# A hybrid sparse-attention decoder block on eight cores: the attention units of 768 and 1024 keys of the first four heads change places

## The chip, the cores and the metric

The kernel runs as one program on all eight cores of one Trainium2 chip. Each core computes 128 of the 1024 sequence rows, from its own copy of the inputs, and no core waits for another. The metric is the device time in microseconds of the slowest core.

## The reference

One layer of a decoder block for a sequence of 1024 rows and a width of 1024, in float32. Cut to what matters here:

```python
h = rms_norm(x, norm_mix[l])
q, k, v, qi, ki, wi, u, gates = jnp.split(h @ w_in[l], IN_SPLITS, axis=-1)
# indexer: each query keeps its 256 best causal keys
s = relu(einsum('bqhd,bsd->bqhs', qi, ki));  s = einsum('bqhs,bqh->bqs', s, wi)
_, idx = lax.top_k(where(causal, s, -inf), 256)
# 8 heads of 64 share one k and v; ALiBi distances; softmax over the kept keys
logits = einsum('bqhd,bqkd->bhqk', q, k[idx]) * scale - slopes * dist
a = einsum('bhqk,bqkd->bqhd', softmax(logits), v[idx])
merged = g_attn * (a @ w_branch_attn[l]) + g_pool * (p @ w_branch_pool[l])
x = x + merged @ w_out[l]
x = x + (silu(h2 @ w_ffn_gate[l]) * (h2 @ w_ffn_up[l])) @ w_ffn_down[l]
```

## The kernel before, in words

The code writes one instruction list for each engine by hand, with semaphores between them. No scheduler reorders anything: each engine takes its list in order, and an instruction that waits holds up all that stand behind it.

The stages, in order: the keys of all 1024 positions and the indexer; the top-256 search (31 bisection steps on DVE and ACT, under which PE computes the queries, the pooling branch and the gates); the mask of kept keys, `bias`; the attention; the merge with the gates and the output projection; and the feed-forward part, in 11 blocks.

**The rows of a core.** The 128 rows come as four runs of 32, run k starting at 256 k + 32 x core. A row of run k sees at most 256 (k + 1) keys, so the four runs need 256, 512, 768 and 1024 keys.

**The attention** works on eight units. A unit is one run with four of the eight heads (a group), so 4 x 32 = 128 rows of scores. `UNITS` lists them as (run, group); the place u in this list sets the order of the work on every engine, and the buffers. The text calls them unit 0 to unit 7. For unit u the steps are:

- PE, `products(u)` (L938, L939): query times keys into PSUM banks 0, 1 (even u) or 2, 3 (odd u), in pieces of at most 512 keys. Then `distances(u)` (L945) adds mask and distances, and waits for `bias`.
- DVE, `row_maximum(u)` (L1259, L1261): maximum of each row, and its negative.
- ACT, `softmax_exp(u)` (L673): exponential with that bias and its sum, into `probs`.
- PE, `turn_probs(u)` (L742): transposes `probs` in blocks of 128 keys. A unit of more than 512 keys is turned into banks 4 and 5, and from unit 2 on its turn waits until ACT has copied the unit before it out (`probst_done`).
- ACT, `probs_out(u)` (L681): copies the turned block out of PSUM.
- PE, `values(u)` (L968), DVE `scaled(u)`, PE `turn_heads(u)` (L974), DVE `attn_out(u)` (L1279).

**The orders around the change.** PE runs `products(0)`, `products(1)`, six pieces of the pooling branch (L788) with `distances(0)` and `distances(1)` between the last of them, and then for each u: `turn_probs(u)`, `products(u+2)`, `distances(u+2)`, `values(u-1)`, `turn_heads(u-2)`. ACT runs `softmax_exp(0)` and then for each u: `softmax_exp(u+1)`, `probs_out(u)`, and after `probs_out(0)` the second half of `m_pool` (L667). DVE runs `row_maximum(0)`, `row_maximum(1)`, and then for each u: `inverse(u)`, `row_maximum(u+2)`, `scaled(u-1)`, `attn_out(u-2)`. From unit 6 on PE also takes the attention's branch product (L788 on `attn_t`) between the turns. POOL splits the output weights meanwhile, and SP's queue loads the weight ring, each slot of which waits for PE's last use.

A matmul of 32-bit operands that are not of the rounded kind shows as two instructions in the trace (L788, for instance).

Of the kernel before, what the change touches and what calls it, by code (L numbers as in the profile page):

```python
# [57 lines left out]
QUERIES_AT = {4 * b - 2: b for b in range(1, IH // 2)}  # L58
HG = 2
HPG = NH // HG  # L60
UNITS = [(1, 0), (3, 0), (2, 0), (0, 0), (3, 1), (2, 1), (1, 1), (0, 1)]
FIRST_GROUP = 1 + max(u for u, (_, g) in enumerate(UNITS) if g == 0)
OUT_BANKS = (1, 3)
KEY_BANKS = (3, 0)
# [29 lines left out]
def hybrid_block(nc):  # L94
# [14 lines left out]
    with ExitStack() as ctx:  # L109
# [5 lines left out]
        def sb(name, shape, dt=F32, size=4):  # L115
            a = nc.alloc_sbuf_tensor_at(name, shape, dt, offset=place["at"])
            place["at"] += (size * int(np.prod(shape[1:])) + 31) // 32 * 32
            return a
# [68 lines left out]
        qss, qrs = sb("qss", [P, NH]), sb("qrs", [P, NH])  # L187
        row_max, neg_max = sb("row_max", [P, len(UNITS)]), sb("neg_max", [P, len(UNITS)])
        row_sum, row_inv = sb("row_sum", [P, len(UNITS)]), sb("row_inv", [P, len(UNITS)])
        heads_out = sb("heads_out", [P, 2, HD])  # L190
# [63 lines left out]
        def pair(b):  # L254
            return ps[:, b:b + 2, :].rearrange("p b n -> p (b n)")

        def turned(u):

            return pair(4) if UNITS[u][0] > 1 else ps[:, 4 + u % 2 if u else 6, :]

# [3 lines left out]
        def keys_of(u):  # L264
            return 2 * P * (UNITS[u][0] + 1)

# [245 lines left out]
        def _(act):  # L512
# [156 lines left out]
            def softmax_exp(u):  # L669
                act.wait_ge(nm_done, u + 1)  # L670
                if u >= 2:
                    act.wait_ge(tp_done, u - 1)
                act.activation(probs[:, u % 2, 0:keys_of(u)], pair(2 * (u % 2))[:, 0:keys_of(u)], ACT.Exp,  # L673
                               bias=neg_max[:, u:u + 1], accum_out=row_sum[:, u:u + 1]).then_inc(ex_done, 1)
# [9 lines left out]
            softmax_exp(0)  # L684
            for u in range(len(UNITS)):
                if u + 1 < len(UNITS):
# [746 lines left out]
```

## Time and profile before

| what | us |
|---|---|
| median of 2 runs | 255.36 (255.25 to 255.47) |
| the profiled execution | 254.78 |
| its slowest core, core 1, first to last instruction | 253.0 |
| its other cores | 248.7 to 252.6 |
| PE busy on core 1 | 237.3 (94%) |
| DVE, ACT, POOL busy | 193.2, 155.3, 80.6 |

The profile follows the slowest core. The 1.78 us between its span and the time of the execution lie around the program. The chain of waits, followed back from the last instruction, is 62% PE and 21% DVE. All times of rows are from the start of the span of the core named.

### The profile page before, as it was taken

The numbers are of one execution on the slowest core, as the hardware profiler recorded it, in microseconds if no ns is written. First come the engines' busy times: TensorE is split into PE (matmuls) and PEld (weight loads), VectorE is DVE, ScalarE is ACT, GpSimd is POOL, SyncE is SP. The second block draws the span as 40 slices with busy tenths as digits, with TensorE's granted clock in tenths as the row PEclk, the third lists the DMA queues.
The fourth block names the chain that finished last, engine by engine and source line by source line (L and its number), as shares of the span: only waits on it lengthen the run. The fifth ranks groups of instructions, "written<-read, shape, count | busy, mean of one in ns | idle before, by whom it ended". The sixth has DMA issues, their size and how long they took to land.

```text
span 253.0 us, 3408 instructions; the slowest of 8 cores (248.7 to 253.0 us)
## 1 busy us (share of the span) xinstructions
PE 237.3 (94%) x1154; PEld 185.0 (73%) x1154; DVE 193.2 (76%) x321; ACT 155.3 (61%) x264; POOL 80.6 (32%) x75
## 2 busy tenths in 40 slices
PE   7597999999999997788999899999999999999994
PEld 6596999775956553447984587888888888888873
DVE  0676994899888888984635765698898889888972
ACT  2138846764786977647546035887669666966640
POOL 2004136006989889349990000300000000000040
PEclk9799999999999999999999999999999999999999
DMA  5995999999999999984001759999999999991002
GB/s 87 310 255 181 295 316 258 359 321 295 317 339 351 350 347 342 381 307 167 3 0 53 267 209 330 299 325 328 367 338 346 342 346 335 350 370 52 0 0 83
DMA packets 11329, 65.27 MB, mean 258 GB/s; under 512 B 1520, under 2 KB 2544, under 8 KB 4272
## 3 DMA queue, kind: packets, MB, share of 16 engines
q1 hardware_dynamic: 10736, 64.54, 76.3%
q10 hardware_dynamic: 576, 0.52, 1.0%
q8 instruction: 9, 0.15, 0.3%
q14 instruction: 8, 0.07, 0.1%
HBM read 64.53 MB, written 0.52 MB: 257 GB/s over the span
## 4 chain that ended last, share of the span: by engine, by line
PE 62%; DVE 21%; DMA 6%; issue 5%; ACT 4%; SPq 1%; DVEq 0%; ACTq 0%
DVE reached L1209 10%; PE ps L1079 8%; PE ps L1084 8%; PE ps L1080 8%; DMA x_own<-x_rows 6%; PE ps L803 4%; PE ps L1057 4%; PE ps L1058 4%; PE ps L1059 4%; PE ps L742 3%; PE ps L968 3%; PE ps L788 3%; PE ps L777 3%; DVE flip_word L1225 3%; DVE threshold L1227 3%
## 5 line engine op out<-in xcount | busy, mean ns | idle before, releaser
L1124 DVE TENSOR_TENSOR ring_lo<-ring,high 128x2048 fp32r<-128x2048 f32 (+1 forms) x34 | 75.1, 2232 | 12.2 <-ACT high L700 12.1
L700 ACT ACTIVATE high<-ring 128x2048 fp32r<-128x2048 f32 x33 | 62.0, 1910 | 3.1 <-PE ps L1041 3.1
L1079 PE MATMUL ps<-high,h_hi 128*128 128x512 f32 x88 | 35.4, 402 | 0.0
L1080 PE MATMUL ps<-ring_lo,h_hi 128*128 128x512 f32 x88 | 34.3, 390 | 0.0
L580 ACT ACTIVATE probs<-scores,threshold 128x464 f32<-128x464 f32 x31 | 21.2, 683 | 12.7 <-DVE threshold L1227 8.7
L507 POOL TENSOR_TENSOR ring_lo<-ring,high 128x1024 fp32r<-128x1024 f32 x1 | 2.9, 2901 | 81.7 <-ACT high L700 81.7
L753 PE MATMUL ps<-ring,h_t 128*128 128x512 f32 x64 | 28.1, 592 | 0.0
L803 PE MATMUL ps<-w_key_sb,x_t 128*128 128x192 f32 x128 | 24.0, 345 | 4.0 <-DVE w_key_sb L1139 3.3
L1209 DVE TENSOR_SCALAR_CACHE_REDUCE reached<-scores,threshold 128x560 uint8<-128x560 f32 (+1 forms) x32 | 26.0, 811 | 1.2
L803 PEld LDWEIGHTS ps<-w_key_sb,x_t 128*128 128x128 f32 x128 | 22.1, 201 | 4.4 <-issue 3.4
L1084 PE MATMUL ps<-high,h_lo 128*128 128x512 f32 x88 | 23.6, 390 | 0.0
L753 PEld LDWEIGHTS ps<-ring,h_t 128*128 128x128 f32 x64 | 12.0, 190 | 13.6 <-issue 13.4
L1084 PEld LDWEIGHTS ps<-high,h_lo 128*128 128x128 f32 x88 | 16.5, 188 | 3.5
L1079 PEld LDWEIGHTS ps<-high,h_hi 128*128 128x128 f32 x88 | 16.6, 188 | 3.3
L1080 PEld LDWEIGHTS ps<-ring_lo,h_hi 128*128 128x128 f32 x88 | 16.6, 188 | 3.2
L731 ACT ACTIVATE act_hi<-ps 128x256 fp32r<-128x256 f32 x11 | 4.2, 384 | 22.7 <-PE ps L742 22.7
L1150 DVE TENSOR_REDUCE x_sqr<-x_sq 128x128 f32<-128x1024 f32 x8 | 15.4, 1939 | 3.5 <-ACT x_sq L539 3.4
L1057 PE MATMUL ps<-high,act_hi 128*128 128x512 f32 x44 | 17.6, 400 | 0.4 <-DVE act_lo L1124 0.4
L1058 PE MATMUL ps<-ring_lo,act_hi 128*128 128x512 f32 x44 | 17.5, 397 | 0.0
L1059 PE MATMUL ps<-high,act_lo 128*128 128x512 f32 x44 | 17.4, 395 | 0.0
L777 PE MATMUL ps<-h_t,ring 128*128 128x128 f32 (+4 forms) x128 | 16.5, 286 | 0.0
L777 PEld LDWEIGHTS ps<-h_t,ring 128*128 128x128 f32 x128 | 16.3, 191 | 0.3
(193 smaller groups left out, 444.3 us busy)
## 6 DMA issues: line engine op xcount, KB each, us to landing
ring<-w_ring SPq DMA_DIRECT2D x55, 1024.0 KB, 12.0
x_t<-x_tiles SPq DMA_DIRECT2D x7, 512.0 KB, 8.9
x_own<-x_rows SPq DMA_DIRECT2D x2, 512.0 KB, 13.1
w_key_sb<-w_key SPq DMA_DIRECT2D x4, 192.0 KB, 7.9
x_t<-x_tiles ACTq DMA_DIRECT2D x4, 128.0 KB, 7.5
out<-merged SPq DMA_DIRECT2D x2, 256.0 KB, 2.0
m_pool<-x_halo SPq DMA_DIRECT2D x1, 256.0 KB, 15.2
inv_count_sb<-inv_count SPq DMA_DIRECT2D x1, 256.0 KB, 15.8
```

The costliest lines, as they stand in the source:

```text
L700: act.activation(high[:, (f + 2) % HIGH, :], ring[:, n % RING, :], ACT.Copy).then_inc(hi_done, 1)
L753: last = nc.tensor.matmul(dst, stationary(c), wide(f"{name}.{c // 4}")[:, c % 4, :], start=c == 0, stop=c == n - 1)
L777: last = nc.tensor.matmul(dst, wide(f"{name}.{c // 4}")[:, c % 4, cols], moving(c), start=c == 0, stop=c == KD - 1)
L803: last = nc.tensor.matmul(ps[:, 4 + t % 4, 0:3 * HD], x_t[:, t % 4, c, :], w_key[:, c, :], start=c == 0, stop=c == KD - 1)
L1057: nc.tensor.matmul(dst, s_hi, m_hi, start=first, stop=False)
L1058: nc.tensor.matmul(dst, s_hi, m_lo, start=False, stop=False)
L1059: return nc.tensor.matmul(dst, s_lo, m_hi, start=False, stop=last)
L1079: nc.tensor.matmul(dst, h2_hi[:, 4 * k + c, :], hi[:, c, :], start=k == 0 and c == 0, stop=False)
L1080: nc.tensor.matmul(dst, h2_hi[:, 4 * k + c, :], lo[:, c, :], start=False, stop=False)
L1084: last = nc.tensor.matmul(dst, h2_lo[:, 4 * k + c, :], hi[:, c, :], start=False, stop=k == 1 and c == 3)
L1124: return nc.vector.tensor_tensor(dst, a, b, ALU.subtract)
L1209: nc.vector.tensor_scalar(reached[:, cols], scores[:, cols], value, first, compare, ALU.add, accum_out=into[:]).then_inc(counted, 1)
```

## The change

One table entry pair changes places. Units 1 and 2 of the first group of heads were runs 3 and 2, and become runs 2 and 3: unit 1 now has 768 keys and unit 2 has 1024. All else in the file is the same.

```diff
-UNITS = [(1, 0), (3, 0), (2, 0), (0, 0), (3, 1), (2, 1), (1, 1), (0, 1)]
+UNITS = [(1, 0), (2, 0), (3, 0), (0, 0), (3, 1), (2, 1), (1, 1), (0, 1)]
```

Both units have more than 512 keys, so the banks into which they are turned and the waits of their turns are the same as before.

On PE, from the first product of unit 1 to the second turn, the list before is (L938 and L939 are products, L945 distances, L788 the pooling branch, L742 turns, L968 values):

```order
L938 MATMUL ps<-k_hi,q_st 128x512
L939 MATMUL ps<-k_lo,q_st 128x512
L788 MATMUL ps<-ring,pool_t 128x512 x6
L945 MATMUL ps<-bias,spread 128x512
L788 MATMUL ps<-ring,pool_t 128x512
L945 MATMUL ps<-bias,spread 128x512 x2
L788 MATMUL ps<-ring,pool_t 128x512
L742 MATMUL ps<-ident,probs 128x128 x4
L938 MATMUL ps<-k_hi,q_st 128x512
L939 MATMUL ps<-k_lo,q_st 128x512
L938 MATMUL ps<-k_hi,q_st 128x256
L939 MATMUL ps<-k_lo,q_st 128x256
```

and with the change:

```order
L938 MATMUL ps<-k_hi,q_st 128x256
L939 MATMUL ps<-k_lo,q_st 128x256
L788 MATMUL ps<-ring,pool_t 128x512 x6
L945 MATMUL ps<-bias,spread 128x512
L788 MATMUL ps<-ring,pool_t 128x512
L945 MATMUL ps<-bias,spread 128x512
L945 MATMUL ps<-bias,spread 128x256
L788 MATMUL ps<-ring,pool_t 128x512
L742 MATMUL ps<-ident,probs 128x128 x4
L938 MATMUL ps<-k_hi,q_st 128x512
L939 MATMUL ps<-k_lo,q_st 128x512
L938 MATMUL ps<-k_hi,q_st 128x512
```

The short second piece has moved from unit 2's products, behind the first turn, to unit 1's products, ahead of the pooling branch. The turn of unit 1 behind it has 6 blocks in place of 8, and the turn of unit 2 has 8 in place of 6.

On ACT, from the first exponential of the attention, the change is (- before, + now):

```order
 L673 ACTIVATE probs,row_sum<-ps,neg_max 128x512
-L673 ACTIVATE probs,row_sum<-ps,neg_max 128x1024
+L673 ACTIVATE probs,row_sum<-ps,neg_max 128x768
 L681 ACTIVATE probs_t<-ps 128x512
 L667 ACTIVATE m_pool<-ps 128x512
-L673 ACTIVATE probs,row_sum<-ps,neg_max 128x768
+L673 ACTIVATE probs,row_sum<-ps,neg_max 128x1024
+L681 ACTIVATE probs_t<-ps 128x768
+L673 ACTIVATE probs,row_sum<-ps,neg_max 128x256
 L681 ACTIVATE probs_t<-ps 128x1024
```

The exponential that stands ahead of unit 1's copy is now the one of 1024 keys, and the copy itself is of 768. The DVE list keeps its order, with the widths of the maxima of units 1 and 2 exchanged.

## Rows read from the trace of the kernel before

**Rows 1.** Cores: span, mean granted TensorE clock.

```profile
core 1: 253.0 us, clock 0.993
core 7: 251.7 us, clock 0.993
```

**Rows 2.** Core 1 by stretch: length, busy time (instructions) by engine, PEclk, DMA share, GB/s.

```profile
112.47:117.42 4.95, 3.98 (x29) 3.48 (x30) 2.60 (x10) 4.23 (x8) 4.87 (x3) 1.00 0.80 303
117.42:130.09 12.67, 12.44 (x97) 11.41 (x97) 6.86 (x24) 6.82 (x15) 12.51 (x6) 1.00 0.01 1
155.00:250.00 95.00, 94.37 (x422) 76.17 (x421) 79.10 (x59) 64.20 (x57) 4.90 (x2) 1.00 0.77 263
```

**Rows 3.** Core 1, chain of waits: start us, length us, what.

```profile
116.37 0.92 ACT probs_t L681
117.29 0.14 issue
117.42 0.85 PE ps L742 x6
```

**Rows 4.** Core 1, timeline of PE: start us, us, what, idle before.

```profile
109.35 0.50 PE L945 MATMUL ps<-bias,spread 128*128 128x512 f32 x1 [0.51 <-DVE bias L1254]
112.88 0.47 PE L938 MATMUL ps<-k_hi,q_st 128*128 128x512 f32 x1
114.22 1.10 PE L742 MATMUL ps<-ident,probs 128*128 128x128 f32 x8
115.51 1.00 PE L968 MATMUL ps<-kv_nat,probs_t 128*128 128x64 f32 x8
117.42 0.85 PE L742 MATMUL ps<-ident,probs 128*128 128x128 f32 x6 [0.92 <-ACT probs_t L681]
118.03 0.47 PE L938 MATMUL ps<-k_hi,q_st 128*128 128x512 f32 x1
119.50 1.89 PE L968 MATMUL ps<-kv_nat,probs_t 128*128 128x64 f32 x16
122.61 1.45 PE L968 MATMUL ps<-kv_nat,probs_t 128*128 128x64 f32 x12
124.00 1.04 PE L742 MATMUL ps<-ident,probs 128*128 128x128 f32 x8
124.79 0.47 PE L938 MATMUL ps<-k_hi,q_st 128*128 128x512 f32 x1
130.09 1.12 PE L788 MATMUL ps<-ring,attn_t 128*128 128x512 f32 x2 [0.20 <-DVE attn_t L1279]
```

**Rows 5.** Core 1, timeline of DVE.

```profile
114.20 0.96 DVE L1259 TENSOR_REDUCE row_max<-ps 128x1 f32<-128x768 f32 x1 [1.20 <-PE ps L945]
119.70 1.23 DVE L1259 TENSOR_REDUCE row_max<-ps 128x1 f32<-128x1024 f32 x1 [2.80 <-PE ps L945]
```

**Rows 6.** Core 1, timeline of ACT.

```profile
115.38 0.90 ACT L673 ACTIVATE probs<-ps,neg_max 128x768 f32<-128x768 f32 x1 [0.24 <-DVE neg_max L1261]
116.27 1.01 ACT L681 ACTIVATE probs_t<-ps 128x1024 f32<-128x1024 f32 x1
118.31 0.81 ACT L681 ACTIVATE probs_t<-ps 128x768 f32<-128x768 f32 x1 [0.57 <-PE ps L742]
121.15 1.11 ACT L673 ACTIVATE probs<-ps,neg_max 128x1024 f32<-128x1024 f32 x1 [2.02 <-DVE neg_max L1261]
122.25 0.38 ACT L681 ACTIVATE probs_t<-ps 128x256 f32<-128x256 f32 x1
```

**Rows 7.** Core 7, timeline of PE and ACT.

```profile
100.95 0.50 PE L938 MATMUL ps<-k_hi,q_st 128*128 128x512 f32 x1 [2.68 <-ACT pool_t L625]
111.60 0.48 PE L938 MATMUL ps<-k_hi,q_st 128*128 128x512 f32 x1
113.62 0.60 ACT L667 ACTIVATE m_pool<-ps 128x512 f32<-128x512 f32 x1
114.12 0.90 ACT L673 ACTIVATE probs<-ps,neg_max 128x768 f32<-128x768 f32 x1
116.17 0.84 PE L742 MATMUL ps<-ident,probs 128*128 128x128 f32 x6 [0.59 <-ACT probs_t L681]
```

**Rows 8.** Core 7, one stretch of PE: length, busy (instructions), PEclk, DMA share, GB/s.

```profile
101.50:106.00 4.50, 4.50 (x9) 0.62 0.98 343
```

## The prediction

> **What bounds the kernel now.** I read the cores first: core 1 is the slowest and core 7 is 1.3 us shorter [rows 1]; every sum below is for core 1, and core 7 serves as a second pattern. Then the busy time by stretch [rows 2]. In the first five microseconds of the attention loop PE is busy for 3.98 of 4.95 us, and the rest is waiting. From 117.42 to 130.09 it is busy for 12.44 of 12.67 us, and in the feed-forward part for 94.37 of 95.00. So what makes PE late at 117.42 is paid at the end, unless a later wait swallows it, and such waits are small.
>
> The chain of waits tells what sets 117.42 [rows 3]: not PE's own work, but ACT's copy of unit 1 out of PSUM, which ends near 117.29; the turn of unit 2 follows 0.14 us behind. PE had idled for 0.92 us there [rows 4]. The chain behind that copy must be rebuilt for the new widths: scores of unit 2 on PE, their maximum on DVE, the exponential on ACT, and only then the copy of unit 1, since ACT takes its list in order.
>
> **The change part by part.** No instruction count changes but for split widths; the same products, maxima, exponentials and copies are done. What changes is which side of the wait at 117.42 they lie on.
>
> *Unit 1 shrinks from 1024 to 768 keys, ahead of the loop.* Its products lose about 0.23 us and its distances 0.12 us (below). On core 1 the pooling branch then starts earlier, but PE already waits 0.51 us for the mask ahead of the distances of unit 0 [rows 4], and behind that for the second half of the mask and the first exponential. So this gain is hidden: DVE's mask sets the start, and the first products behind the first turn stay at 112.88. Without that cover it would count; core 7 shows that case, below. The maximum and the exponential of unit 1 get shorter too, and are off the chain, since ACT waited 0.24 us for unit 2's maximum even with the long ones ahead [rows 6].
>
> *Unit 2 grows from 768 to 1024 keys, on the chain.* Step by step on core 1:
>
> 1. Scores of unit 2. From the start of 1024-key products to the start of their maximum takes 119.70 - 118.03 = 1.67 us; for 768 keys it took 114.20 - 112.88 = 1.32 [rows 4, 5]. The maximum starts at 112.88 + 1.67 = 114.55. That is 0.35 later, and 0.35 is also the price of the 256 keys, of which I gave 0.23 to the products.
> 2. Maximum and its negative. From the start of the maximum to the exponential: 121.15 - 119.70 = 1.45 for 1024 keys, 115.38 - 114.20 = 1.18 for 768 [rows 5, 6]. The exponential starts at 116.00, in place of 115.38 (+0.62).
> 3. Exponential, start to the next ACT instruction: 122.25 - 121.15 = 1.10 for 1024 keys, 116.27 - 115.38 = 0.89 for 768 [rows 6]. The copy of unit 1 starts at 117.10 (+0.83).
> 4. Copy of unit 1: 0.81 for 768 keys, in place of 1.01 for 1024 [rows 6]. It ends at 117.91 (+0.63), and with the same 0.14 of delay the turn of unit 2 starts at 118.05.
> 5. The turn of unit 2: 8 blocks take 124.79 - 124.00 = 0.79 to the next product, 6 took 118.03 - 117.42 = 0.61 [rows 4]. The products of unit 4 start at 118.84 (+0.81).
>
> PE itself is in time for step 5: ahead of that turn it takes 0.35 more for unit 2's scores and 0.18 less for 6 blocks in place of 8, and it stood idle for 0.92 us there. That idle time grows to about 1.5 us (0.92 + 0.63, less about 0.1 for the two terms and for a short wait ahead of the turn of unit 1, which goes).
>
> *Behind it.* The values of unit 1 now take 12 instructions and those of unit 2 take 16, before 16 and 12 [rows 4]; 0.44 us earlier, then 0.44 later, zero in sum once unit 2's values are done. The copy of unit 2, 1.01 in place of 0.81 long, starts near 119.13 and ends near 120.15; the turn of unit 3 needs it only after 1.47 us of products (119.50 - 118.03, so 120.31) and 12 values, near 121.7, so that stays covered. Were that cover gone, it would cost 0.2. The exponential of unit 4 and its turn both move by 0.81. The gate at 130.09, where PE waits 0.20 us for the attention output of unit 3, hangs on the values of unit 4 and moves along. POOL's splitting of the output weights and the loads of the ring don't follow `UNITS`: the ring is full and the DMA share from 117.42 to 130.09 is 0.01 [rows 2], and its next loads wait for PE, so they shift with it.
>
> **Sum:** 0.35 + 0.27 + 0.21 - 0.20 + 0.18 = +0.81 us. The profiled execution would go from 254.78 to 255.6. It lies 0.58 below the median of 255.36; on the median the forecast is 255.36 + 0.81 = 256.2. All durations have rows, so the sum has little spread of its own; delays between engines may add or take 0.1.
>
> **The rivals.**
>
> *A. The hidden gain counts: +0.44.* On core 7 the pooling branch, not the mask, set the pace: its clock in 101.5 to 106 was at 0.62 on average, so partly at the lower of the two levels [rows 8], after an idle time of 2.68 us [rows 7], and the branch ended late. There unit 1's smaller products and distances bring the loop 0.35 earlier: unit 2's products start at 111.25 in place of 111.60, its maximum at 112.92, its exponential at 114.37, the copy at 115.47, and the turn at 116.42 in place of 116.17 [rows 7]. With step 5 that is +0.25 + 0.18, about +0.44, or 255.8. The core that sets the time would have to be of this kind; in this trace it isn't. Chance 0.17.
>
> *B. Not slower: the ACT queue decides, and the maximum doesn't.* On core 7 ACT went from the pooling copy at 113.62 straight to the exponential at 114.12, with no wait for the maximum [rows 7]. If that held after the change, the earlier start (0.35), the shorter maximum (0.27) and the shorter exponential (0.21) of unit 1 would all reach unit 2's exponential, at 113.29; copy at 114.39, turn of unit 2 at 115.34, 0.83 earlier, less 0.18 for 8 blocks: -0.65, or 254.7. It decides from an exponential start below about 113.7. Against it: the sum in A puts the maximum's end at 114.37, 0.7 beyond that point. Chance 0.06.
>
> *C. The clock falls.* On core 7 an idle time of 2.68 us went ahead of a fall [rows 7, 8]; the 0.92 us before the turn of unit 2 did not cause one, the stretch around it being at 1.00 on core 1 [rows 2]. The new 1.5 us lie between. A fall like that one would cost 4.5 x (1 - 0.62) = 1.7 us, now on PE's path: +0.81 + 1.7 = +2.5, or 257.9. Chance 0.09.
>
> The Trainium skill speaks for this rival: "TensorE: Matmul & The Clock Gate", section "Part 4: PE-mode transpose", says that transposes don't count as a busy PE in the way matmuls do, and the stretch ahead of the products of unit 4 would hold two turns around the idle time. By that rule the time would be C's. The trace of before has the same mixture, 8 and 6 blocks around 0.92 us of idle, at a granted clock of 1.00, so it bears the rule out only weakly.
>
> *D. A later wait swallows most of it: +0.2, or 255.6.* For it: PE does idle for some tenths near the attention's end. Against: those waits hang on PE's own earlier work. Chance 0.08.
>
> The change does act: both order lists differ, so no case of its own for that.
>
> **The numbers.** Forecast +0.81 with chance 0.60; A 0.17, B 0.06, C 0.09, D 0.08. Predicted time 256.2. The range takes in A and D with the spread of the runs below (0.1 around 255.4 to 255.6), and on the upper side 0.7 us, which is what lies between the profiled execution (254.78) and the highest run (255.47): 255.4 to 256.9. It leaves out B and C, 0.15, and a little more. Two per cent, 5.1 us, is about what a measurement of this kernel tells from no change. None of the cases reaches it: within 2% 0.97; slower 0.02, for a clock fall of more length or several; faster 0.01.
>
> **What would show it.** On the slowest core: PE idle ahead of the turn of unit 2 (now x8) for 1.4 to 1.8 us, ended by ACT's copy; the maximum of 1024 keys starting about 1.67 us behind its first product; 1.45 and 1.10 us from there to the exponential and on to the copy; the copy of 768 keys 0.81 long; and from the end of unit 1's exponential on no wait of PE for the maximum of unit 1. From the products of unit 4 to the end, the same distance as before. I am wrong if the idle time there shrinks (B), if the first products of the loop move earlier against the mask (A), if the clock in 112 to 122 is below 1.00 (C), or if PE's wait at the attention's end shrinks (D).

## The result

| | before | changed |
|---|---|---|
| median, us | 255.27 (38 runs) | 257.22 (39 runs) |
| ratio, 95% interval | | 1.0075 (1.0058 to 1.0092) |
| spans of the eight cores in the profiled execution | 248.7 to 253.0 | 249.5 to 254.2 |

The changed kernel is slower by 0.75%, 1.9 us. That is within the two per cent to which the prediction gave 0.97, but the interval doesn't reach 1, and 257.22 us lies outside the range of the prediction (255.4 to 256.9, forecast +0.81 us). A few executions in which a whole die ran slow are left out of the ratio; the medians contain them.

**The profile after.** Its slowest core is core 5. The chain of waits, start us, length us, what:

```profile
113.39 1.24 DVE row_max L1259
114.65 0.16 DVE neg_max L1261
114.86 0.99 issue
116.04 0.71 ACT probs_t L681
116.75 0.14 issue
116.89 1.06 PE ps L742 x8
119.09 0.43 PE ps L939
```

This answers [rows 3]. The chain now goes back from the turn of unit 2 through ACT's copy to the exponential (the 0.99 of "issue" is inside that exponential) and to DVE's maximum, as the prediction rebuilt it. The last line is the new thing: the 512-column product of L939 advances PE by 0.43 us, where the same step took 0.23 before. On the timeline of PE of that core, the rows that answer to [rows 4]:

```profile
116.89 1.06 PE L742 MATMUL ps<-ident,probs 128*128 128x128 f32 x8 [1.68 <-ACT probs_t L681]
118.03 0.63 PE L939 MATMUL ps<-k_lo,q_st 128*128 128x512 f32 x1
120.17 2.04 PE L968 MATMUL ps<-kv_nat,probs_t 128*128 128x64 f32 x12
131.34 1.13 PE L788 MATMUL ps<-ring,attn_t 128*128 128x512 f32 x2 [0.20 <-DVE attn_t L1279]
```

and on core 3 of the same execution, which ran the same instructions:

```profile
118.07 1.06 PE L742 MATMUL ps<-ident,probs 128*128 128x128 f32 x8 [1.69 <-ACT probs_t L681]
120.36 1.45 PE L968 MATMUL ps<-kv_nat,probs_t 128*128 128x64 f32 x12
130.95 1.12 PE L788 MATMUL ps<-ring,attn_t 128*128 128x512 f32 x2 [0.20 <-DVE attn_t L1279]
```

Core 3 goes from the turn to the first product on `attn_t` in 12.88 us, core 5 in 14.45. The busy time by stretch, from the products of unit 4 to that product, core 5 first and core 3 second, tells why. The fields are those of [rows 2], so the last three numbers of each row are PEclk, the DMA share and GB/s; core 3's row starts 0.03 us behind its product:

```profile
117.71:131.34 13.63, 13.41 (x94) 12.10 (x92) 6.84 (x24) 6.71 (x13) 13.47 (x5) 0.87 0.00 1
118.92:130.95 12.03, 11.81 (x92) 10.78 (x90) 6.79 (x24) 6.71 (x13) 11.87 (x5) 1.00 0.01 1
```

The granted clock of core 5 is 0.87 there, because it is at the lower level (1.2 GHz) for much of the first microseconds (0.63 on the average from 116.90 to 121.00); core 3 is at 1.00, as core 1 was before [rows 2].

**A ruler for all kernels.** The cores start and receive their data at different times, so their spans differ by 4 us within one execution. I therefore measure each core from the start of the second mask half on DVE (`bias`) to the first attention branch product on PE (the gate). Everything that the change touches behind the mask lies between them. Before, on core 1, that is 130.09 [rows 4] less 110.00, or 20.09 us; the timeline of DVE of the kernel before has the start:

```profile
110.00 0.69 DVE L1254 SCALAR_TENSOR_TENSOR bias<-rank,key_minus_row 128x512 fp32r<-128x512 f16 x1
```

On core 5 of the changed kernel that row is at 108.82, and 131.34 - 108.82 = 22.52. The distance from the gate to the end is 122.8 to 123.2 in both kernels, so nothing is given back later.

| kernel, from its profile | mask to gate, us, and number of cores | PE idle ahead of unit 2's turn |
|---|---|---|
| before | 20.1 (4), 20.2 to 20.4 (4) | 0.92 to 0.94; 0.56 to 0.59 |
| changed | 20.93 (6), 22.53 (2) | 1.68 to 1.69 |

In the second group of the kernel before, the clock had fallen ahead of the mask. So, against the first group, the change costs 0.83 us on a core whose clock holds, and 2.43 where it falls in the attention loop behind the mask (below: "in the loop"): such a fall costs 1.6.

### The profile page after: what moved, and what is told of

It reads as the page before. It is cut to its first block, busy times and chain, and to the rows that moved or that the text cites. A ratio compares the mean times of both kernels' runs of the same rounds, so it can differ in the third digit from the quotient of the medians.

```text
span 254.2 us, 3408 instructions; the slowest of 8 cores (249.5 to 254.2 us)
## 1 busy us (share of the span) xinstructions
PE 239.0 (94%) x1154; PEld 187.2 (74%) x1154; DVE 193.2 (76%) x321; ACT 155.7 (61%) x264; POOL 81.1 (32%) x75
## 4 chain that ended last, share of the span: by engine, by line
PE 62%; DVE 21%; DMA 5%; issue 4%; ACT 3%; SPq 2%; DVEq 0%
DVE reached L1209 9%; PE ps L1079 8%; PE ps L1084 8%; PE ps L1080 8%; DMA x_t<-x_tiles 5%; PE ps L803 4%; PE ps L1057 4%; PE ps L1058 4%; PE ps L1059 4%; PE ps L968 3%; PE ps L742 3%; PE ps L788 3%; PE ps L777 3%; DVE flip_word L1225 3%; DVE threshold L1227 3%
## 5 line engine op out<-in xcount | busy, mean ns | idle before, releaser
L731 ACT ACTIVATE act_hi<-ps 128x256 fp32r<-128x256 f32 x11 | 4.2, 384 | 22.6 <-PE ps L742 22.6
```

## The experiments

The theory: the queue of waits costs 0.83 us on every core, and the idle time that it makes lets the clock fall on some cores, at 1.6 us each. Since the time is that of the slowest of eight cores, falls on some of them show in large part. The rival: the part beyond 0.83 us has another cause than this idle time, such as the new order itself or the spread of the cores.

**The changed kernel again**, twice, each time measured beside the kernel before and some of the versions below.

> The changed kernel again, so that the others of this call have it beside them on the same chip. Both theories: 1.9 us over the kernel before, mask to gate (second mask half on DVE to the first attention branch product on PE) 20.93 us on cores whose clock stays at 1.00 and about 22.5 on those where it falls in the loop.

Ratio 1.0085 (1.0053 to 1.0117). Five of eight cores fell, among them the slowest, core 1, here by stretch from 117.50 on (PEclk 0.59):

```profile
117.50:121.00 3.50, 3.23 (x13) 2.87 (x14) 0.00 (x0) 1.61 (x4) 3.50 (x3) 0.59 0.00 0
```

> The changed kernel once more, as the partner of the others of this call. 1.8 to 2.1 us over the kernel before; per core 20.93 us from mask to gate where the clock holds in the loop, 22.5 where it falls, and falls on about 4 cores of 10.

Ratio 1.0068 (1.0035 to 1.0101); four cores fell in the loop. With the first profile that is 11 of 24 cores, and 0.83 + 11/24 x 1.6 = 1.6 us on the average core. Over all executions measured here the mean span of all cores rose by less, 1.30 (250.72 to 252.02), and that of the slowest core by 1.80 (253.01 to 254.81); beside e1 the mean rose by 1.14 (250.78 to 251.92). So the three profiles hold more falls than the average execution. With the 0.75 that e2 shows without falls in the loop, the two rises stand for falls on a quarter to a third of the cores (an estimate, (1.14 - 0.75) / 1.6 and (1.30 - 0.75) / 1.6).

Which cores fall goes with what their clock did ahead of the mask. Nine of the 24 cores came through a wait of 2.7 to 2.9 us there at the full clock and then waited 0.74 us for the mask: all nine fell in the loop. Ten had already fallen ahead of the mask: two of them fell again. Five had shorter waits at first and waited 1.6 us or more for the mask: none fell in the loop. In e9, PE of core 0 and then of core 7, the 11 us up to the mask and a stretch from 4.4 us behind the mask to the gate (length, busy, PEclk, DMA share, GB/s):

```profile
94.94:105.94 11.00, 7.56 (x21) 1.00 0.88 305
110.29:128.44 18.15, 16.25 (x117) 0.91 0.10 40
95.85:106.85 11.00, 8.30 (x20) 0.84 0.68 235
111.20:127.78 16.58, 14.68 (x116) 1.00 0.22 78
```

No run here shows why an earlier fall mostly spares a core the later one.

Core 4 of this run shows a second place for a fall. Its timeline of PE:

```profile
108.26 0.50 PE L945 MATMUL ps<-bias,spread 128*128 128x512 f32 x1 [1.91 <-DVE bias L1254]
110.45 1.91 PE L788 MATMUL ps<-ring,pool_t 128*128 128x512 f32 x2
```

It waited 1.91 us for the mask, and the second branch product behind took 1.91 us, where the same two instructions took 1.02 on core 6 of this execution, which held its clock. This cost it 1.0 us (mask to gate 21.96).

**Filling the idle time of the changed kernel.** `keep_busy(bank, n)` puts n matmuls of a block of ones into a PSUM bank that nothing reads.

```diff
             for u in range(len(UNITS)):
+                if u == 2:
+                    pe.wait_ge(bpool_done, 2)
+                    keep_busy(7, 6)
                 turn_probs(u)
```

> The changed kernel, with six unused 128-column matmuls on PE (about 0.2 us each) in the idle time ahead of the turn of unit 2; nothing else waits for them. Theory (the queue delay costs 0.83 us on every core, and the longer idle time lets the clock fall on some cores, 1.6 us each, which the slowest of eight cores mostly shows): no fall in the loop on any core, 20.9 us from mask to gate on all, time 0.8 us over the kernel before, ratio 1.003. Rival (the second microsecond has another cause than the clock, such as a different spread of starts): time stays 1.9 us over, ratio 1.0075.

Ratio 1.0052 (1.0027 to 1.0077). Timeline of PE, core 0:

```profile
114.63 1.56 PE L829 MATMUL ps<-ones 128*128 128x128 f32 x12
116.48 1.06 PE L742 MATMUL ps<-ident,probs 128*128 128x128 f32 x8 [0.29 <-ACT probs_t L681]
117.62 0.39 PE L939 MATMUL ps<-k_lo,q_st 128*128 128x512 f32 x1
```

The turn still waits for ACT, but PE idles for 0.29 us only. No core fell in the loop; seven stand at 20.92 to 20.94 us. The eighth, which was the slowest, fell earlier, after waiting 1.94 us for the mask (22.11), and this is the kind of fall that the filling does not touch. The delay of 0.83 us stays, 1.0033 by itself, and the measured ratio holds it within its interval; but the interval also holds the 1.0075 of the rival, so the ratio alone doesn't decide. The mean span of the eight cores, over all executions of the three kernels, does better: 250.78 in the kernel before, 251.92 in the changed one (e1) and 251.53 here, +1.14 and +0.75, with a standard error of 0.12 on their difference. So the falls in the loop are one part of the loss and the queue is the other. The slowest core lost 0.5 us more than the queue's 0.8 (ratio 1.0052), which is not accounted for; the fall at the mask may be in it. Only two of these eight cores were of the kind that fell nine times out of nine (core 4 and core 7); e10 has three more.

**The same idle time in the kernel before.** The order of units is the old one; ACT gets an unused copy.

```diff
             def probs_out(u):
                 n = keys_of(u) // P
                 act.wait_ge(tp_done, u + 1)
+                if u == 1:
+                    act.activation(equal[:, 0:2 * HALF], g_attn[:, 0:2 * HALF], ACT.Copy)
```

> The kernel before, order of units untouched, with an unused ACT copy of 1024 columns (about 0.9 to 1.0 us) ahead of the copy of unit 1, so that PE's idle time ahead of the turn of unit 2 is about 1.9 us in place of 0.92. Theory: the turn 0.95 us later on all cores, and clock falls in the loop on some cores as in the changed kernel, so 2.0 to 2.6 us over the kernel before. Rival (the falls need the changed order, not the idle time): +0.95 us on all cores, no falls, ratio 1.0037.

Ratio 1.0114 (1.0081 to 1.0147). Core 6, timeline of PE, lines two further down than before:

```profile
117.26 1.03 PE L744 MATMUL ps<-ident,probs 128*128 128x128 f32 x6 [1.87 <-ACT probs_t L683]
118.52 0.63 PE L941 MATMUL ps<-k_lo,q_st 128*128 128x512 f32 x1
```

Idle 1.51 to 1.87 us, and three of eight cores fell: 22.6 to 22.7 us from mask to gate, the others 21.0 to 21.3. The rival is out: no changed order is needed for the falls, only the wait. The size missed: +2.9 us, where I had expected 2.0 to 2.6; with six executions the interval (from +2.1) still reaches into that.

> The kernel before with the unused ACT copy of e3_before_delayed and eight unused matmuls (1.7 us) in the idle time it makes. Theory: the 0.95 us of delay stay, the falls in the loop go, so 21.04 us from mask to gate on every core whose clock held earlier, and 0.95 us over the kernel before, ratio 1.0037, in place of the 2.5 or so of e3. Rival (the delay itself costs more than the turn's shift): ratio stays near 1.010.

This is the fourth corner, with `keep_busy(7, 8)` at the place of e2. Ratio 1.0038 (1.0013 to 1.0064). Core 1, timeline of PE:

```profile
116.47 2.00 PE L831 MATMUL ps<-ones 128*128 128x128 f32 x16
118.50 0.85 PE L744 MATMUL ps<-ident,probs 128*128 128x128 f32 x6
```

No core fell in the loop, and mask to gate is 21.03 to 21.04 on those that had not fallen earlier. The delay stays and the rest of the loss is gone, as the theory had it. The intervals of e3 and e10, each against the kernel before, don't meet, so this pair shows what e2's ratio left open: the falls go with PE's idle time and not with the delay.

> The kernel before with the same six unused matmuls. They take about 1.3 us, and the idle time is only 0.6 to 0.92 us, so the turn of unit 2 comes 0.4 us later. Theory: no falls in the loop in the kernel before either, so there is nothing to win, +0.4 us, ratio 1.0015. Rival (the kernel before already pays for falls in this place in many runs): faster than before by up to 1 us.

Ratio 1.0013 (0.9990 to 1.0035). Core 5, timeline of PE:

```profile
115.62 1.56 PE L829 MATMUL ps<-ones 128*128 128x128 f32 x12
117.02 0.82 PE L742 MATMUL ps<-ident,probs 128*128 128x128 f32 x6
```

The unused matmuls are longer than the idle time and push the turn by 0.3 us (20.38 in place of 20.09 on six cores; the other two fell ahead of the mask, with 20.96 and 22.28). There was nothing to win: no core of the kernel before fell here in its profile.

> The kernel before with an unused ACT copy of 512 columns (0.5 us) ahead of unit 1's copy: PE idle about 1.4 us ahead of the turn of unit 2, between the 0.92 at which no fall was seen and the 1.5 to 1.9 at which some were. Theory, taken as a matter of idle time: +0.5 us and falls on fewer cores than at 1.7, 0 to 2 of 8. If falls need the full 1.5 us: none, and ratio 1.002.

The unused copy has 512 columns. Ratio 1.0034 (1.0001 to 1.0067). Core 1, timeline of PE:

```profile
118.24 0.85 PE L744 MATMUL ps<-ident,probs 128*128 128x128 f32 x6 [1.45 <-ACT probs_t L683]
```

Idle 1.44 us on seven cores (1.11 on the eighth), and no fall: 20.6 us, the 0.5 of the delay. Four of the seven had come through the 2.7 us wait at the full clock and waited 0.5 us for the mask, much like the nine cores that all fell at 1.68. In one profile this is no proof that 1.44 us are safe.

**The wait itself.** One ACT instruction of the changed kernel is moved:

```diff
             for u in range(len(UNITS)):
+                if u == 1:
+                    probs_out(u)
                 if u + 1 < len(UNITS):
                     softmax_exp(u + 1)
-                probs_out(u)
+                if u != 1:
+                    probs_out(u)
```

> The changed kernel with one ACT instruction moved: the copy of unit 1 ahead of the exponential of unit 2. In the profile of the changed kernel ACT idles 1.34 us ahead of that exponential, and unit 1 is turned well before, so the copy (0.8 us) fits into the idle time. Theory (the turn of unit 2 waits for the copy, which stands behind the exponential in ACT's list): the turn then waits only for its own exponential, near 5.16 - 0.75 = 4.4 us behind unit 2's products in place of 5.16, PE idle about 0.9 us, no falls, mask to gate about 20.2 us, time 0.0 to 0.3 us over the kernel before. Rival (the maximum of 1024 keys is the wait, and the copy is not): no change against the changed kernel, +1.9 us.

Ratio 1.0001 (0.9977 to 1.0024). Core 3, timeline of ACT, and below it PE:

```profile
115.03 0.81 ACT L681 ACTIVATE probs_t<-ps 128x768 f32<-128x768 f32 x1 [0.55 <-PE ps L745]
115.83 1.11 ACT L673 ACTIVATE probs<-ps,neg_max 128x1024 f32<-128x1024 f32 x1
```

```profile
117.08 1.09 PE L745 MATMUL ps<-ident,probs 128*128 128x128 f32 x8 [0.90 <-ACT probs L673]
```

The copy runs where ACT had idled, the turn of unit 2 now waits for its own exponential, PE idles 0.90 us, no core falls in the loop, and all eight stand at 20.16 to 20.19. The whole loss is gone with the changed order in place. This shows that the loss comes through the place of the copy behind the exponential in ACT's list, and not from the sizes by themselves.

> The kernel before with the same move. Here unit 1 is turned only when ACT is about to start unit 2's exponential, so the copy of 1024 keys (1.0 us) delays that exponential by about 0.8 us, and the turn then waits for the exponential: turn of unit 2 about 0.2 us earlier or the same. Theory: -0.2 to +0.1 us. Rival (copy first is better in itself, whatever the order of units): -0.7 us.

Ratio 0.9992 (0.9968 to 1.0016). In the old order the copy delays the exponential, as expected, and the turn comes 0.1 us earlier: 20.0 us on the three cores that had not fallen earlier. The five that had stand at 20.29 to 20.62 and, one of them, at 21.91.

**The early wait.** In both kernels some cores fall ahead of the mask, as core 7 of [rows 7, 8] did: four of eight in the profile of the kernel before, five, two and three in those of the changed one. `keep_busy(4, 11)` behind `products(0)` fills that wait.

> The kernel before with only the eleven unused matmuls in the 2.7 us wait ahead of unit 1's products. Theory: no early falls, all cores at 20.1 us from mask to gate, where four of eight had 20.3, so -0.1 to -0.3 us. Rival (the unused matmuls run past the wait and delay the pooling branch): +0.2 us or more.

Ratio 0.9984 (0.9965 to 1.0003). All eight cores stand at 20.09 to 20.10: the early falls are gone, with the 0.1 to 0.3 us that they cost in the profile of the kernel before. They can cost far more: on core 3 of e4 and core 0 of e6 the lower clock lasted through most of the pooling branch (7.5 us for the 12 instructions that take 5.3 at the full clock), and mask to gate was 1.9 us longer than on the undisturbed cores beside them. No gain beyond the interval.

> As the changed kernel with the copy of unit 1 first, and unused matmuls in both waits of PE: six ahead of the turn of unit 2 (up to 1.3 us) and eleven in the 2.7 us wait ahead of unit 1's products, into a free bank. Theory: the clock then falls in neither place; the early falls, which hit half of the cores in every profile so far, cost little as the mask hides them. Six fillers are too long for an idle time of 0.9, so the turn may be 0.4 us late: 0.2 to 0.6 us over the kernel before. Rival (early falls cost the slowest core too): faster than before.

Ratio 1.0005 (0.9978 to 1.0032), all cores at 20.44 to 20.46: six fillers are too long for an idle time of 0.9 and delay the turn by 0.3, as in e4. No early fall was left.

> A version meant to beat both: the order of units of the kernel before, unit 2's products and distances ahead of unit 0's turn, and eleven unused matmuls in the 2.7 us wait. Unit 2's scores are ready 0.41 us earlier, of which ACT's queue lets 0.24 to 0.34 through to the copy of unit 1, while unit 1's turn still waits for its exponential: turn of unit 2 0.3 us earlier, 19.8 us from mask to gate, idle 0.6 us, no falls. Together with the early filling -0.3 to -0.6 us, ratio 0.998. If ACT's queue were the bound already: -0.1 to -0.3 from the filling alone.

The old order of units, with the fillers of e8 and this on PE:

```diff
-                turn_probs(u)
+                if u:
+                    turn_probs(u)
                 if u + 2 < len(UNITS):
                     products(u + 2)
                     distances(u + 2)
+                    if u == 0:
+                        turn_probs(u)
```

Ratio 1.0000 (0.9974 to 1.0026). Core 1, timeline of ACT:

```profile
115.06 0.59 ACT L667 ACTIVATE m_pool<-ps 128x512 f32<-128x512 f32 x1
115.53 0.91 ACT L673 ACTIVATE probs<-ps,neg_max 128x768 f32<-128x768 f32 x1
```

The exponential no longer waits for the maximum, but ACT's queue holds it: mask to gate 19.95, 0.15 less than e8 and not the 0.3 that I expected. No version tried beats the kernel before by more than its interval.

## Why the prediction was wrong

Its sum for the queue of waits was right. What it had wrong is the clock, which stood in the sum at nothing. Step by step, the changed kernel's core 5 against the working:

| step | predicted | measured |
|---|---|---|
| products to maximum of unit 2 | 1.67 | 113.39 - 111.71 = 1.68 |
| maximum to exponential | 1.45 | 114.84 - 113.39 = 1.45 |
| exponential to copy | 1.10 | 115.94 - 114.84 = 1.10 |
| turn of unit 2, to the next product | 0.79 | 117.71 - 116.89 = 0.82 |
| mask to gate, clock held | +0.81 | +0.83 |

The rows of step three, timeline of ACT:

```profile
114.84 1.11 ACT L673 ACTIVATE probs<-ps,neg_max 128x1024 f32<-128x1024 f32 x1 [1.34 <-DVE neg_max L1261]
115.94 0.80 ACT L681 ACTIVATE probs_t<-ps 128x768 f32<-128x768 f32 x1
```

- **The step that failed is the clock behind the longer idle time: left out of the forecast and kept for rival C with a chance of 0.09.** I weighed the fall as one event for the whole kernel, present or absent. It can come on each of the eight cores, and the time is the largest of them: each of the three profiles of the changed kernel has it, on two, five and four cores, at 1.6 us each. The sign that I had named for C, a clock below 1.00 in 112 to 122, is there on those cores.
- The idle time was also longer than I wrote, 1.68 us and not 1.5. I had PE ready for the turn of unit 2 about 0.1 us later than before; it was ready 0.1 us earlier (6.39 us behind the mask on core 5, 6.50 before on core 1), since unit 1's turn of 6 blocks was shorter by more than the 0.18 of my sum (0.57 us to the next product where 8 blocks had taken 0.85), and the short wait ahead of it went.
- The price of a fall, 1.7 us from [rows 8], was nearly right (1.6). C's own total of +2.5 us is what a fallen core shows (+2.43); the kernel shows +1.9, since the core with the latest mask, which would be the slowest, is not always among the fallen: in the first profile core 3 has its mask at 110.02 and held its clock, core 5 at 108.82 and fell, and their spans are 253.8 and 254.2.
- The range ended at 256.9 because it left C out as a whole. A core-wise count from the trace of before was at hand: of seven cores with an early wait of about 2.7 us four had fallen, and of four with 0.92 to 0.94 ahead of the turn none. A straight line between gives a fifth of the cores at 1.5 us (an estimate), and with eight cores a fall on at least one of them is then more likely than not.
- The rule from the Trainium skill ("TensorE: Matmul & The Clock Gate", section "Part 4: PE-mode transpose"), that transposes don't count as a busy PE as matmuls do, spoke for C, and falls did come. Whether the turns around the idle time have a part in them stays open: each filled kernel had the same turns and no falls in the loop, but also hardly any idle time (0.29 us in e2).
- **A** had the mechanism right: on the cores that fell early the first turn moved from 2.67 to 2.81 us behind the mask to 2.47. It gives 20.93 in place of 20.2 to 20.4, +0.55 to +0.7, where I had +0.44.
- **B** is out: ACT waited 1.34 us for the maximum of unit 2. **D** is out: the time from the gate to the end did not change.

Open: how much of the loss comes from falls at the mask, as on core 4 of e9. Unit 1's smaller products end the pooling branch earlier, and so lengthen PE's wait there. In the profiles of the changed kernel one such fall was seen on 24 cores, and one in e2.

## What to carry to other kernels

A step that only moves work across a wait is priced by rebuilding the waiting engine's queue up to the release; durations from rows of the same width gave that here to 0.03 us. Then look at the idle time that this leaves on PE, and at what the clock did after such waits on every core, not on the slowest alone. A fall that is possible on each of eight cores is in the slowest one's time far more often than a core's own share says, and which cores it meets can depend on what their clock did microseconds before.

## What the runs showed of the hardware

I had not expected falls at so short a wait. Ahead of the turn of unit 2, with turns and 64-column products around the idle time: idle 0.56 to 0.94 us, no falls on 32 cores (the kernel before, e5, e6 and e8); 1.44, none on 7 cores; 1.51 to 1.87, falls on 14 of 32 cores (the changed kernel three times and e3). A fall cost 1.6 us. Within one execution, cores with the same idle time of 1.68 us differed in whether they fell, and this went with their clock ahead of the mask: nine of nine fell that had held it through a wait of about 2.7 us, two of ten that had fallen there. Six unused 128-column matmuls in the wait kept the clock at 1.00 on all eight cores of e2, and eight did so in e10.
